# Even layer of a two-layer encoder step: order of the projected chunks, place of the window sums, softmax instructions and output tiles

## The diff under test

- The input projection's order becomes pooling groups 3, 2, 1, 0, then v, k, and four of q. GpSimd makes group 3's window sums (four additions over 571 or fewer columns, the scaling, the difference) between the split of slab 7 and that of slab 8; VectorE makes the other three.
- Scores of unit 0 are issued ahead of the last q chunk, and unit 0's normalisation follows on VectorE before that chunk is taken out; the transposes of unit 0 come right after the chunk, then four output tiles, then the scores of unit 1.
- The first halves of all eight output chunks are handed out by tiles (one to four) at two places in every unit, none whole after the last unit. The first chunk of the second half is made in the idle accumulators, its first token half before the last block's attention output is ready.
- Softmax takes four heads in one instruction where it took two; a negated copy of the sinks saves one more. The probabilities have tiles of their own, no longer in h's.
- The rotation (in both layers) shuffles and multiplies in PSUM, and PSUM is released after its last step and not after the second.
- From the fifth slab on, each split is made in pieces of 512 columns: four instructions for a slab, not two.
- At the end of the program the table load and ScalarE's weighting of chunks 1, 3, 5 come ahead of the last square; the last chunk is squared and summed in two parts (304 and 240 tokens).

```diff
+PIECE = 512
+        e_wide = r2("wide_sum", [P, 2, UE])
+        probs = [r2(f"probs{b}", [P, 1024]) for b in range(2)]
+        probsT = [r2(f"probsT{b}", [P, 2, 512]) for b in range(2)]
-        EVEN_FILL = {0: 0, 1: 1, 2: 2, 4: 3, 6: 4, 8: 5, 9: 6}
+        POOL_ORDER, POOL_ACC = [1, 0, 2, 3], [1, 1, 0, 1]
+        EVEN_FILL = {-1: (0, 4), 0: (1, 3), 1: (1, 2), 2: (1, 2), 3: (2, 2), 4: (2, 1), 5: (1, 2), 6: (1, 2),
+                     7: (1, 1), 8: (0, 1), 9: (1, 1)}
...
-                pool.tensor_scalar(w_hi[:, k], w_raw[:, k % RAW], 1.0, 0.0, ALU.mult, ALU.add).then_inc(w_hi_done, 1)
+                size = 1024 if first else PIECE
+                for at_ in range(0, 1024, size):
+                    part = slice(at_, at_ + size)
+                    ins = pool.tensor_scalar(w_hi[:, k, part], w_raw[:, k % RAW, part], 1.0, 0.0, ALU.mult, ALU.add)
+                ins.then_inc(w_hi_done, 1)
...
+            def wide_windows():
+                pool.wait_ge(evac, 1)
+                u, src = e_u[:, 3], e_u[:, 3]
+                for k in range(4):
+                    w, dst = 1 << k, e_wide[:, k % 2]
+                    lo = 2 * w - 1
+                    if k:
+                        pool.wait_ge(wide_sum, k)
+                    pool.tensor_tensor(dst[:, lo:UE], src[:, lo:UE], src[:, lo - w:UE - w], ALU.add).then_inc(wide_sum, 1)
+                    src = dst
...
             for k in range(RING):
                 if k == 2:
                     pool.wait_ge(h_ready, KC)
                 split(0, k, first=True)
+            for k in range(RING):
+                split(1, k)
+            wide_windows()
...
             def even_side(n):
                 if n == 4:
-
-                    pe.wait_ge(evac, 4)
+                    pe.wait_ge(in_even, 16 * NEVEN)
+                    pe.wait_ge(evac, 3)
+                    pool_product(0)
+                if n == 5:
+                    pe.wait_ge(evac, 5)
                     pe.wait_ge(rms_ready, 1)
                     for t, (c, w) in enumerate(TILES):
                         ins = pe.transpose(psum[0:w, t // 4, (t % 4) * P:(t % 4 + 1) * P], e_vT[:, c:c + w], ident)
                     ins.then_inc(turned, 1)
...
+                if n == 6:
+                    pe.wait_ge(y_lo_done, 1)
+                    pool_product(1)
+                if n == 7:
+                    pe.wait_ge(v_out, 1)
+                    pool_product(2)
+                if n == 8:
+                    even_scores(0)
+                    pe.wait_ge(y_lo_done, 2)
+                    pool_product(3)
...
-            even_scores(0)
-            even_scores(1)
-            pe.wait_ge(evac, EVEN_IN)
-            pool_product(0, 3)
-            for u, (b, c) in enumerate(EU):
...
+            in_projection(0, 0, 0, EVEN_IN, even_side)
+            even_turns(0)
+            even_fill(-1, 1)
+            even_scores(1)
+            for u in range(len(EU)):
+                if u:
+                    even_turns(u)
+                    even_values(u - 1)
+                even_fill(u, 0)
+                if u + 2 < len(EU):
+                    even_scores(u + 2)
+                even_fill(u, 1)
             even_values(9)
-            for m in range(len(EVEN_FILL), KC):
-                out_fill(S_EVEN_OUT, m, 0, EVEN_IN)
-            pe.wait_ge(y_lo_done, 9)
-            for m in range(KC):
+            s = S_EVEN_OUT + 4
+            pe.wait_ge(w_ready, s + 1)
+            pe.wait_ge(y_lo_done, 4 + 3)
+            for half in range(2):
+                if half:
+                    pe.wait_ge(y_lo_done, 9)
+                cols = slice(half * HALF, (half + 1) * HALF)
+                for c in range(4):
...
+            for m in range(1, KC):
...
-                    pe.wait_ge(rope_done, 5 + 4 + u + 1)
+                    pe.wait_ge(evac, EVEN_IN + 17 + u + 1)
...
+                load_tables(EXP_LN_SET)
+                for c in range(KC - 1):
...
+                    square(c, 4)
+                    if c in POOL_LAST:
+                        ac.activation(x[:, c], x[:, c], ACT.Copy, scale=norm_w[:, 4, c:c + 1]).then_inc(x_weighed, 1)
...
+                ac.activation(sq[:, c % 2, 0:ONE], x[:, c, 0:ONE], ACT.Square).then_inc(sq_one, 1)
+                ac.wait_ge(x_upd, upd0 + c + 1)
+                ac.activation(sq[:, c % 2, ONE:T], x[:, c, ONE:T], ACT.Square).then_inc(sq_ready, 1)
...
             ffn(1, 3, X_ODD + 2 * KC)
-            dma(io["tails"][:, 1], tails[:, :, :], out_done)
-            for c in POOL_LAST:
-                ac.activation(x[:, c], x[:, c], ACT.Copy, scale=norm_w[:, 4, c:c + 1]).then_inc(x_weighed, 1)
-            rms(4, 2)
...
-            def rotate(acc, z, swapped, rope, kT, qT_dst):
-
-                o(ve.stream_shuffle(halves(swapped), pair(acc), PARTNER))
-                o(ve.tensor_tensor(halves(z), pair(acc), halves(rope[:, 0]), ALU.mult), evac)
+            def rotate(acc, z, rope, kT, qT_dst):
+
+                o(ve.tensor_tensor(halves(z), pair(acc), halves(rope[:, 0]), ALU.mult))
                 o.wait()
-                o(ve.tensor_tensor(swapped, swapped, rope[:, 1], ALU.mult))
+                o(ve.stream_shuffle(pair(acc), pair(acc), PARTNER))
+                o.wait()
+                o(ve.tensor_tensor(pair(acc), pair(acc), halves(rope[:, 1]), ALU.mult))
                 o.wait()
                 if kT is None:
-                    o(ve.tensor_tensor(qT_dst, z, swapped, ALU.add), rope_done)
+                    o(ve.tensor_tensor(halves(qT_dst), pair(acc), halves(z), ALU.add), evac)
...
+            for n in range(3):
+                even_in(n)
+            o(ve.tensor_scalar(neg_sinks[:, :], const("sinks"), -1.0, None, ALU.mult))
+            ve.wait_ge(in_even, 16 * NEVEN)
+            pool_windows(1)
+            even_in(3)
+            scale_rope(e_rope)
+            pool_windows(0)
+            even_in(4)
+            pool_windows(2)
+            even_in(5)
+            pooled_low(0)
+            even_in(6)
+            pooled_low(1)
+            even_in(7)
+            pooled_low(2)
             even_max(0)
+            even_in(8)
+            pooled_low(3)
+            even_normalise(0)
+            even_in(9)
+            even_add(-1, 1)
             even_max(1)
...
```

More of the change, by code:

```diff
@@ L283, in build @@
         last_rstd, x_weighed = sem("last_rstd"), sem("x_weighed")
+        x_one, sq_one = sem("x_one"), sem("sq_one")
         EU = [(b, c) for b in range(5) for c in range(2)]
         OU = [(b, h) for b in range(5) for h in range(4)]
-        EVEN_FILL = {0: 0, 1: 1, 2: 2, 4: 3, 6: 4, 8: 5, 9: 6}
+        POOL_ORDER, POOL_ACC = [1, 0, 2, 3], [1, 1, 0, 1]
+        EVEN_FILL = {-1: (0, 4), 0: (1, 3), 1: (1, 2), 2: (1, 2), 3: (2, 2), 4: (2, 1), 5: (1, 2), 6: (1, 2),
+                     7: (1, 1), 8: (0, 1), 9: (1, 1)}
+        even_at, even_end, count = {}, {}, 0
+        for u in range(-1, 10):
+            for place in range(2):
+                at_, count = count, count + EVEN_FILL[u][place]
+                even_at[u, place] = (at_, count)
+                assert at_ == count or at_ // 4 == (count - 1) // 4
+                if at_ < count and count % 4 == 0:
+                    even_end[u, place] = count // 4 - 1
+        assert count == 4 * KC
         ODD_FILL = {-1: (0, 8), 0: (1, 2), 1: (1, 2), 2: (1, 1), 3: (1, 3), 4: (1, 3), 5: (1, 3), 6: (1, 3),
@@ new lines, in split @@
+                ins.then_inc(w_hi_done, 1)
+                pool.wait_ge(w_hi_done, s + 1)
+                for at_ in range(0, 1024, size):
+                    part = slice(at_, at_ + size)
+                    ins = pool.tensor_tensor(w_lo[:, k, part], w_raw[:, k % RAW, part], w_hi[:, k, part].bitcast(F32),
+                                             ALU.subtract)
+                ins.then_inc(w_ready, 1)
+            def wide_windows():
+                pool.wait_ge(in_const, 16)
+                pool.wait_ge(in_even, 16 * NEVEN)
+                pool.wait_ge(setup, 1)
+                pool.wait_ge(evac, 1)
[7 more added lines that the diff above has]
+                    src = dst
+                pool.wait_ge(wide_sum, 4)
+                dst = e_wide[:, 0]
+                pool.tensor_tensor(dst[:, PS:PS + 16], src[:, PS:PS + 16], const("inv_count")[:, 48:64], ALU.mult)
+                pool.tensor_scalar(dst[:, PS + 16:UE], src[:, PS + 16:UE], 1.0 / 16, 0.0, ALU.mult, ALU.add).then_inc(wide_sum, 1)
+                pool.wait_ge(wide_sum, 5)
+                pool.tensor_tensor(e_diff[:, 3, 0:SEQ], dst[:, PS:PS + SEQ], u[:, PS:PS + SEQ], ALU.subtract)
+                pool.tensor_tensor(e_diff[:, 3, SEQ:T], dst[:, UE - SMP:UE], u[:, UE - SMP:UE],
+                                   ALU.subtract).then_inc(wide_diff, 1)
@@ L560, in _, with pool_product @@
             pe.wait_ge(setup, 1)
-            def pool_product(g, acc):
-                pe.wait_ge(diff_ready, g if g else 4)
+            def pool_product(p):
```

(188 more changed lines are left out.)

87 lines of the change are left out of this document (32 added, 55 removed).

## What the kernel has to compute

```python
def pool_mixer(u, prev, pos, w_pool, scale):       # 4 groups of 128 channels, windows 2, 4, 8, 16
    ext = jnp.concatenate([prev, u], axis=1)
    csum = cumulative sum of ext over tokens
    for g, w in enumerate(POOL_WINDOWS):
        total = csum[base:base + l] - csum[base - w:base - w + l]      # of this group's channels
        diff = total / jnp.minimum(w, pos + 1) - ext[POOL_STATE:]
        outs.append(diff @ w_pool[g])
    return concatenate(outs) * scale

def even_mixer(h, ...):
    u, q, k, v = jnp.split(h @ w_in, ...)          # 512, 512, 128, 128 columns
    ya = pool_mixer(u, ...)
    q, k = rope_partial(q, pos), rope_partial(k, pos)
    yb = windowed attention, 8 query heads on 2 key heads, softmax with one learned sink logit per head
    return concatenate([ya, yb]) @ w_out

x = x + even_mixer(rms_norm(x)); x = x + conv_ffn(rms_norm(x))
x = x + odd_mixer(rms_norm(x));  x = x + conv_ffn(rms_norm(x))     # odd: GLA beside differential attention
y = rms_norm(x)
```

## The kernel as it stood

| | |
|---|---|
| time before, median of 3 runs | 1270.98 us (1270.24 to 1275.65) |
| the profiled execution's own time | 1270.85 us |
| its span in the profile | 1269.1 us |
| mean granted TensorE clock | 0.988 of full speed |
| TensorE (PE) busy | 1215.1 us (96%) |
| VectorE (DVE) busy | 883.4 us (70%) |
| GpSimd (POOL) busy | 735.7 us (58%) |
| ScalarE (ACT) busy | 292.1 us (23%) |
| chain that ended last | PE 88%, DVE 8%, ACT 2%, issue 1% |

### Profiler output for the unedited kernel

One profiled execution on the slowest core, in us unless ns is written; L12 is line 12 of the kernel. 1 busy time (PEld: TensorE's weight loads), 2 busy tenths in 40 slices (PEclk: granted clock), 3 DMA queues, 4 the chain that ended last, 5 costly groups with the idle time before them and its releaser, 6 DMA issues.

```text
span 1269.1 us, 23149 instructions
## 1 busy us (share of the span) xinstructions
PE 1215.1 (96%) x8605; PEld 1150.3 (91%) x8605; DVE 883.4 (70%) x1294; ACT 292.1 (23%) x626; POOL 735.7 (58%) x566
## 2 busy tenths in 40 slices
PE   6969899999999999999999998899999999999995
PEld 6967799999999999999999986799999999999995
DVE  6987588999999941217544688767999999972222
ACT  3015332222222200003111166423222222210002
POOL 6732257676677676666653441256666666666661
PEclk9989899999999999999999999999999999999998
DMA  6310022322322223224222311132322222233221
GB/s 213 117 59 28 26 84 83 100 83 83 96 86 83 90 93 100 91 91 129 84 84 67 102 51 35 34 111 84 98 85 83 93 89 83 86 96 100 88 77 72
DMA packets 35556, 108.92 MB, mean 86 GB/s; under 512 B 5984, under 2 KB 7824, under 8 KB 35504
## 3 DMA queue, kind: packets, MB, share of 16 engines
q1 hardware_dynamic: 29232, 102.51, 25.2%
q10 hardware_dynamic: 6272, 5.67, 1.5%
HBM read 103.04 MB, written 5.13 MB: 85 GB/s over the span
## 4 chain that ended last, share of the span: by engine, by line
PE 88%; DVE 8%; ACT 2%; issue 1%; DMA 0%; POOL 0%; POOLq 0%; ACTq 0%; SPq 0%; DVEq 0%
PE psum L450 18%; PE psum L448 12%; PE psum L449 12%; PE psum L451 11%; PE psum L452 9%; PE psum L437 7%; PE psum L439 7%; PE psum L438 6%; DVE even_winsum L1429 1%; PE psum L789 1%; PE psum L656 1%; DVE small L1650 1%; DVE even_rope_swapped L1411 1%; DVE probs L1500 1%; ACT diff_probs L1142 0%
## 5 line engine op out<-in xcount | busy, mean ns | idle before, releaser
L398 POOL TENSOR_TENSOR w_lo<-w_raw,w_hi 128x1024 fp32r<-128x1024 f32 x187 | 485.9, 2598 | 15.6
L395 POOL TENSOR_TENSOR tick<-tick 1x1 f32<-1x1 f32 x183 | 53.4, 292 | 479.0 <-PE psum L439 240.2
L450 PE MATMUL psum<-h_both,w_hi 128*128 128x480 f32 x704 | 267.1, 379 | 0.0
L448 PE MATMUL psum<-h_both,w_hi 128*128 128x304 f32 x704 | 216.0, 307 | 0.0
L449 PE MATMUL psum<-h_both,w_hi 128*128 128x304 f32 x704 | 212.9, 302 | 0.0
L451 PE MATMUL psum<-h_both,w_lo 128*128 128x304 f32 x704 | 211.0, 300 | 0.0
L396 POOL TENSOR_SCALAR w_hi<-w_raw 128x1024 fp32r<-128x1024 f32 x187 | 197.5, 1056 | 9.5 <-DMA w_raw<-in_weights 8.1
L437 PE MATMUL psum<-h_both,w_hi 128*128 128x272 f32 x608 | 181.2, 298 | 13.6 <-DVE h_both L1241 9.8
L452 PE MATMUL psum<-h_both,w_lo 128*128 128x240 f32 x704 | 191.6, 272 | 0.0
L439 PE MATMUL psum<-h_both,w_lo 128*128 128x272 f32 x608 | 177.1, 291 | 0.0
L438 PE MATMUL psum<-h_both,w_hi 128*128 128x272 f32 x608 | 176.3, 290 | 0.0
(11 more groups left out here) (238 smaller groups left out, 2399.4 us busy)
## 6 DMA issues: line engine op xcount, KB each, us to landing
w_raw<-in_weights SPq DMA_DIRECT2D x187, 512.0 KB, 3.5
x<-in_x SPq DMA_DIRECT2D x8, 272.0 KB, 5.5
out_y<-x SPq DMA_DIRECT2D x8, 272.0 KB, 2.4
out_diff_v_new<-odd_dv ACTq DMA_DIRECT2D x1, 1024.0 KB, 5.3
out_diff_k_new<-odd_kT ACTq DMA_DIRECT2D x1, 1024.0 KB, 4.7
even_rope<-in_rope ACTq DMA_DIRECT2D x1, 544.0 KB, 3.8
odd_rope<-in_rope ACTq DMA_DIRECT2D x1, 544.0 KB, 3.7
consts<-in_consts ACTq DMA_DIRECT2D x1, 384.5 KB, 4.9
```

The source lines that it names most:

```text
L395: pool.tensor_tensor(tick[:, :], tick[:, :], tick[:, :], ALU.mult).then_inc(ticks, 1)
L398: pool.tensor_tensor(w_lo[:, k], w_raw[:, k % RAW], w_hi[:, k].bitcast(F32), ALU.subtract).then_inc(w_ready, 1)
L448: pe.matmul(one, wh, both[:, 0, 0:ONE], start=first, stop=False)
L450: pe.matmul(two, wh, both[:, :, ONE:T], start=first, stop=False)
```

## Measured

The kernel needs nearly the same time, 0.31% less.

| | before | after |
|---|---|---|
| median, 15 runs each on the same chips | 1273.12 us (1270.24 to 1275.67) | 1269.85 us (1266.73 to 1272.52) |
| ratio | | 0.9969, 95% interval 0.9958 to 0.998 |
| span of the profiled execution | 1269.1 us | 1268.1 us |
| VectorE busy | 883.4 us | 733.7 us |
| GpSimd busy | 735.7 us | 798.7 us |

A forecast was written before the change was run, and what follows sets the result against it. TensorE, held up by VectorE in the even layer's first 155 us, was taken as the bound; 9.5 + 3 + 4 + 2 + 2.5 - 1 = 20 us saved gave 1251 us, range 1244 to 1261.

The forecast's parts named there:

- 9.5 us of idle before the first output tile is nearly all recovered, and 3 us of half clock: Even layer before the first output tiles: TensorE's 9.5 us idle nearly all recovered, plus 3 us of half clock there.
- a price of about 1 us on holding PSUM longer: Rotation and slab splits: PSUM held longer, with two more GpSimd instructions per slab, costs about 1 us.
- the attention units recover about 4 of 5.8 us of waiting, and 2 us at low clock: Even layer's attention units: tiles in every step and fewer VectorE instructions recover about 4 us, plus 2 us at low clock.
- the end gives about 2.5 us: End of the program: the 1.28 us table load and the weighting leave the chain, about 2.5 us.
- smaller GpSimd pieces cost a little, and at worst starve the slabs: Slab splits: two more GpSimd instructions per slab, within a cost of about 1 us; at worst later slabs starve TensorE's path.
- The other way that the prediction feared: Every layer: GpSimd's sums beside VectorE and smaller pieces starve later slabs on TensorE's path, 1282 us; any slowdown given 0.05.

## Review

### Why the prediction was wrong

The forecast was faster by 20 us, and the measured change was faster by 3 to 4 us (1273.12 to 1269.85 us, ratio 0.9969). The direction was right, the size was not, and the time lay outside the range.

**Main cause.** The even layer, which was to give most of the 20 us, gave nothing: in the profiled executions it ended 2.9 us later (192.80 to 195.67 us), because two orders on VectorE's queue took back what the change freed. The end of the program, put alone into the kernel before, gave a ratio of 0.9971, as much as the whole change. First, the output tiles of all units share one accumulator, and the add that empties it stood behind the next unit's normalisation. TensorE, which works in order, waited at the next chunk's first tile with finished probabilities behind it, 8.9 us in 92 to 160 us. With the add moved ahead of the normalisation these waits were 1.4 us and the ratio 0.9913. Second, the window sums of three groups stood ahead of k's rotation. TensorE waited 3.4 us for the pooling accumulator. With group 2's sums behind the rotation that wait was gone and the ratio 0.9931. With both moves it was 0.9882, 1255.55 us, and the even layer ended 11.3 us earlier than in the kernel before.

**Step "9.5 us of idle before the first output tile is nearly all recovered, and 3 us of half clock": failed.** The first tile started at 92.51 us before and 90.26 after, 2.3 us earlier and not 9.5. The four tiles of the first chunk, still in part at half clock, took 5.3 us before and 4.7 after, so that term gave 0.6 us and not 3. The work came off VectorE as foreseen: group 3's sums did leave it, and the rotation's multiplication fell from 1330 to 732 ns. What was left out was the order of the work that stayed. k's rotation ended at 50.2 us before and at 60.2 after (timelines of VectorE), because two more groups' sums had been put ahead of it, and behind it stood the step that frees the pooling accumulator. TensorE waited 3.4 us for that, and in this execution ran at the 1.2 GHz level afterwards (0.50 in 61 to 66 us). Then the first tiles needed the accumulator of the last q chunk. Its rotation stands behind unit 0's normalisation, starts at 87.13 us and holds PSUM to its last step, which ends at 90.15: another 2.5 us of waiting, put down to "issue" in the list, and tiles at a clock of 0.66 in 90 to 95 us. The prediction had put a price of about 1 us on holding PSUM longer, together with the smaller pieces.

**Step "the attention units recover about 4 of 5.8 us of waiting, and 2 us at low clock": failed, by sign.** The prediction took away a wait by its name. The waits for probabilities did fall, from 9.6 to 2.8 us over the program, but the time from the first output tile to the output's second half grew from 62.9 to 67.8 us, as tiles placed between a unit's scores and the next transposes brought a wait for the add to x of their own. With the add ahead of the next normalisation it was 60.1 us, with the tiles in whole chunks 63.6, and with the add and group 2's sums both moved 59.1. So the step forecast 6 us, the change lost 4.9, and the repaired order gave 2.9 to 3.9. What keeps it from 6 is not shown. A likely reason, argued and not tested by a run of its own, is a loop that no tile shortens: the copy of the turned probabilities, the next exponentials, normalisation and transposes follow one another on three engines (in the changed kernel 0.6, 1.6, 1.6 and 0.9 us for the unit at 125 us, and the hops between).

**Step "the end gives about 2.5 us": right.** It gave 3.1 us in the two traces (15.8 to 12.7 us from the last output matmul), and put alone into the kernel before a ratio of 0.9971. The last chunk's square and sum in two parts are in that figure too; the parts were not run apart.

**Step "smaller GpSimd pieces cost a little, and at worst starve the slabs": wrong in sign.** With whole instructions the changed kernel took 1281.69 us, 0.95% more, and was slower than the kernel before. A VectorE instruction that reads and writes SBUF waits for the end of the GpSimd instruction under way: 16 columns took 0.17 us, and 2.20 us beside a GpSimd instruction of 2.37 us. The Trainium skill, page "SBUF — State Buffer", section "SBUF: two separate sides", calls the port pair of the two engines "an exclusive lock, not a bandwidth split", held for the whole instruction, and names VectorE operations with two SBUF inputs as ones that need it; by that rule, the trace agrees, with these numbers. In the old order the same pieces gave a ratio of 0.9985 (interval 0.9969 to 1.0), although VectorE was busy 120 us less: a shorter busy time counts only where the chain stands on it. In the traces that small total is a gain of 2.9 us in the odd layer's mixers (289.4 to 286.5) and a loss of 2.4 us in the even layer. So the reordering without the pieces would have been a loss, and the pieces covered it. The other way that the prediction feared, later slabs starved and 1282 us, did not come: no wait of TensorE for GpSimd stands in the changed kernel's list of waits. The 1281.69 us of the kernel with whole instructions match that number by chance only.

**What stays open.** With both moves the kernel is at 1255.55 us, still 4.6 above the forecast, and 2.5 us of waiting for the last rotation before the first tile are still in its trace. Whether the old, shorter hold of PSUM, or the rotation ahead of unit 0's normalisation, would free them was not tried. Nor were group 3's window sums given back to VectorE, or softmax put back to two heads, so what these parts of the change are worth is not known.

### What to carry to other kernels

When filler work goes between the steps of a serial chain, ask of every piece which buffer it needs and where the instruction that frees that buffer stands in the other engine's queue: it has to stand ahead of the chain's next step, not behind it. When work is taken off a busy engine, write down the new time of each result that another engine waits for; the sum of busy time says nothing on the order. Where one engine's short instructions are seen to end with another engine's long one, cut the long ones before judging a new order, and test the cut alone as well, stage by stage: an unchanged total can hide a gain and a loss.

### What the runs showed of the hardware

A VectorE instruction on SBUF operands is held up to the full length of the GpSimd instruction beside it, however small it is (4 columns in the changed kernel: 0.17 us with GpSimd idle, 1.24 us beside 512-column pieces). Splitting the slabs in pieces of 512 columns raised GpSimd's busy time by 56 us in the changed kernel (742.5 to 798.7 us) and lowered VectorE's by 126.5 us (860.2 to 733.7).

The clock does not fall behind every wait of the same length. The kernel with the x add moved had the same wait for the pooling accumulator, 3.5 us, as the changed one, 3.4 us. Their windows, first of the changed kernel, then of the one with the add moved (busy us and instructions of TensorE, its weight loads, VectorE, ScalarE and GpSimd, then the granted TensorE clock, DMA share and GB/s):

```profile
58.00:63.00 5.00, 2.05 (x5) 1.59 (x6) 4.75 (x10) 0.00 (x0) 4.92 (x7) 0.67 0.37 92
63.00:68.00 5.00, 5.00 (x29) 5.00 (x28) 1.68 (x3) 0.71 (x1) 4.80 (x6) 0.65 0.44 148
```

```profile
58.00:63.00 5.00, 2.25 (x14) 2.10 (x15) 4.75 (x10) 0.72 (x1) 4.92 (x7) 1.00 0.30 106
63.00:68.00 5.00, 5.00 (x41) 5.00 (x40) 1.48 (x3) 0.00 (x0) 4.63 (x6) 1.00 0.43 133
```

The clock was 0.67 and 0.65 in the one and 1.00 in the other, and the first transposes came at 87.08 and 84.34 us: 2.7 us of difference with no edit in this stretch. A single execution is therefore not enough to price a wait of this length, and 2.7 us of what the trace with the x add moved gains on the changed kernel's is of this kind.
